# A transformer layer with looked-up experts: mixing two tiles of tokens with one load of the weights

## The edit

The tiles are renumbered: prompt tile 0, prompt tile 1, sample, prompt tiles 2 to 7. They form the groups (0), (1, 2), (3, 4), (5, 6), (7, 8). A group of two is mixed in two steps of the list (136 slots), and each piece of the input, output and query weights is loaded once for both. The stages that run for a whole group are the projections, the convolution, the scores and the searches of the picks; the mixers and the building of the indices run for lane a and then lane b. The U rows of tile i are gathered in step i+2 and its V rows in step i+3 (tile 0: U in step 1, V in steps 2 and 3), spread evenly over the 64 slots behind slot 4; the tail of tile i comes in step i+4. The weight ring is now four units of 512 KB; the 16 narrow columns of the input weights stay on the chip. The convolution is done by scalar-times-tensor instructions, block by block; the caches are loaded at the start; the projections with turned output now include the keys.

```diff
-WRING = 3
+WRING = 4
+UNIT = 1024
 RING = 10
 SLOTS = 68
+PAIR = 2 * SLOTS
 HEAD = 4
+SAMPLE = 2
+COUNT = TILES + 1
+GROUPS = [(0,), (1, 2), (3, 4), (5, 6), (7, 8)]
...
+def plan_pair():
+    plan = [[] for _ in range(PAIR)]
...
+    put("wt", 0, 1, 2)
+    put("rows", 0)
+    put("norm_mix.a", 0, 1, 2)
+    put("norm_mix.b", 4, 5, 6)
+    for j, s in enumerate((7, 9, 12, 14, 18, 20)):
+        put(f"conv_in{j}", s)
...
+    put_fox("a", 33)
+    put_gdn("a", 40)
...
+    put("wt", 68, 68, 69)
+    put("rows", 68)
+    put_gdn("b", 66)
+    put_fox("b", 67)
...
+    for j in range(4):
+        put(f"out{j}", 91 + 2 * j, 92 + 2 * j)
...
     for j in range(HP):
+        put(f"wq{j}", 103 + 2 * j)
+        put(f"scores{j}", 104 + 2 * j)
+        put(f"halves{j}", 105 + 2 * j)
...
+            put(f"pairs{j // 2}", 106 + 2 * j)
+    put("pick_gate.a", *range(121, 128))
+    put("pick_gate.b", *range(128, 135))
...
-STEPS = LAST + 4
-PLANS = [plan_first()] + [plan_front() for _ in range(1, STEPS)]
+STEPS = COUNT + 4
+PLANS = [plan_first()]
+for _s in range(1, STEPS):
+    PLANS.append(plan_pair()[0:SLOTS] if _s % 2 else plan_pair()[SLOTS:])
...
+def weighed_in(s):
+    return 0 if s == 2 else within(s - 3) if s >= 4 else None
+def u_tile(s):
+    return 0 if s == 1 else within(s - 2) if s >= 3 else None
+def tail_tile(s):
+    return within(s - 4)
+def group_in(s):
+    g = (s + 1) // 2
+    return g if g < len(GROUPS) else None
...
+def spread(items, slots, by=1):
+    n = -(-len(items) // by)
+    return [(slots[(j // by) * len(slots) // n], e) for j, e in enumerate(items)]
...
     if _s:
-        for _j in range(u_picks(_s - 1) if _s - 1 <= LAST else 0):
-            _step[HEAD + _j // 2].append(("u", _s - 1, _j))
-        for _t in (_s - 3, _s - 2):
...
+        _t = u_tile(_s)
+        if _t is not None:
+            _us = [("u", _t, j) for j in range(u_picks(_t))]
+            _placed += spread(_us, range(HEAD, SLOTS))
+        _vs = lambda t, a, b: [("v", t, j) for j in range(a, b)]
+        if _s in (2, 3):
+            _placed += spread(_vs(0, 0, 64) if _s == 2 else _vs(0, 64, P - OVER), range(HEAD, SLOTS), 2)
+        _t = within(_s - 3)
+        if _t:
...
+                _placed += spread(_vs(_t, 0, _n - OVER), range(HEAD, SLOTS), 2)
+        _t = within(_s - 4)
+        if _t is not None and _t != SAMPLE:
+            _placed += spread(_vs(_t, P - OVER, P), range(HEAD), 2)
...
-                def project(i, name, actT, rows, turned=False):
+                def project(i, name, actT, lanes, rows=P):
...
+                    if what in TURNED:
+                        for u in range(2):
+                            wt = wait_unit((i, name), u).rearrange("p (k n) -> p k n", k=DK)
                             for k in range(DK):
+                                last = pe.matmul(b[:, 256 * u:256 * u + P * lanes], wt[:, k, :],
+                                                 actT[:, k, 0:P * lanes], start=(k == 0), stop=(k == DK - 1))
+                            if u == 0:
+                                last.then_inc(S["w_half"], 1)
...
-                def pick_halves(i, h):
-                    if h % 2 == 0:
-                        v.wait_ge(*till("sc_out", i, h // 2 + 1))
-                    top16([(sc[:, m, :], sv[:, m, :], si[:, m, :]) for m in (2 * h, 2 * h + 1)], KEYS)
+                def pick_halves(g, h):
+                    v.wait_ge(*till("sc_out", g, h + 1))
+                    top16([(sc[:, l, m, :], sv[:, l, m, :], si[:, l, m, :])
+                           for l in range(len(GROUPS[g])) for m in (2 * h, 2 * h + 1)], KEYS)
```

More of the change, by code:

```diff
@@ L136, in put, with put_gdn, put_fox @@
             plan[s].append(name)
+    def put_gdn(lane, s):
+        put(f"inv0.{lane}", s, s + 1)
+        for l in range(1, LEVELS):
+            put(f"inv{l}.{lane}", s + 2 * l - 1, s + 2 * l, s + 2 * l + 1)
+        s += 2 * LEVELS
+        put(f"state.{lane}", s, s + 2, s + 3, s + 4, s + 5)
+        put(f"gdn_norm.{lane}", s + 6, s + 7)
+    def put_fox(lane, s):
+        for h in range(HB):
+            t = s + 2 * h
+            put(f"fox_s{h}.{lane}", t, t + 1, t + 2)
+            put(f"fox_o{h}.{lane}", t + 3, t + 4, t + 5)
@@ L138, in plan_front @@
     put("wt", 0, 1, 2)
-    put("idx_turn", 0, 1)
     put("rows", 0)
[L141 to L144, removed]
+    put("tail_load", 0)
+    put("norm_mix.a", 0, 1, 2)
     put("h2_sum", 3)
     put("tail_norm", 4, 5, 6)
[L147 to L151, removed]
-    for j in range(4):
-        put(f"gate{j}", 11 + j)
@@ L194, in plan_front @@
-    put("load_x", 60)
-    put("pick_gate", *range(62, 68))
+    put("norm_mix.b", 4, 5, 6)
+    for j, s in enumerate((7, 9, 12, 14, 18, 20)):
+        put(f"conv_in{j}", s)
+    put("conv0", 11)
+    put("gate0", 11)
+    put("conv1", 16)
+    put("gate1", 16)
+    put("proj0", 16, 17)
+    put("ctok.a", 18, 23, 24)
+    put("ba_f", 22)
+    put("conv2", 22)
+    put("gate2", 22)
+    put("gates", 23, 24)
+    put("fox_k0", 23)
+    put("fox_k1", 25)
+    put("gdn.a", 25, 26, 27, 28, 29)
+    put("gate3", 27)
@@ new lines, in plan_pair @@
+    put("proj1", 27, 28)
+    put("fox_q0", 28)
+    put("tail_fin", 29, 30, 31)
+    put("fox_q1", 30)
+    put("fox_keys.a", 30, 31, 32)
+    put("fox_v0", 32)
+    put("fox_v1", 34)
+    put_fox("a", 33)
+    put("g0", 36)
+    put("g1", 38)
+    put_gdn("a", 40)
+    put("h1_back", 40)
+    put("fox_norm.a", 53, 54)
+    put("mixB.a", 55, 56)
+    put("kst.a", 56, 57)
+    put("ctok.b", 57, 58, 59)
+    put("gdn.b", 59, 60, 61, 62, 63)
+    put("fox_past.b", 62, 63, 64)
+    put("mixA.a", 64, 65)
@@ L196, in plan_front @@
+    put("h1_back", 122)
+    put("pick_gate.b", *range(128, 135))
     return plan
 def plan_first():
[L201 to L205, removed]
@@ L206, in plan_first @@
-    plan = ["norm_mix"] * 3
-    for n, own in enumerate(ins):
-        plan += own + between.get(n, [])
+    plan = ["norm_mix.a"] * 3
+    for j in range(6):
+        plan += [f"conv_in{j}"] + ([f"conv{j // 2}"] if j % 2 else [])
+        if j == 3:
+            plan += ["ctok.a"]
+    plan += ["ctok.a", "ba_f", "gates", "ctok.a", "fox_k0", "gates", "gdn.a", "fox_k1", "gdn.a", "fox_q0", "gdn.a",
+             "fox_q1", "gdn.a", "fox_v0", "gdn.a", "fox_keys.a", "fox_v1", "fox_keys.a", "g0", "fox_keys.a", "g1"]
@@ new lines, in group_in, with weighed_at, tail_at @@
+def group_in(s):
+    g = (s + 1) // 2
+    return g if g < len(GROUPS) else None
+def weighed_at(i):
+    return 2 if i == 0 else i + 3
+def tail_at(i):
+    return i + 4
+def owner(s, name):
+    if name in TAIL_STAGES:
+        return tail_tile(s)
+    if name == "h1_back":
+        return within(s - 3)
+    if name == "wt":
+        return weighed_in(s)
+    if name == "rows":
+        return u_tile(s)
+    g = group_in(s)
+    if g is None or "." not in name:
+        return g
+    lane = "ab".index(name[-1])
+    return GROUPS[g][lane] if lane < len(GROUPS[g]) else None
@@ L271 @@
 for _s, _plan in enumerate(PLANS):
-    _seen = dict.fromkeys(name for own in _plan for name in own if name in PIECES and owner(_s, name) is not None)
+    _seen = dict.fromkeys(name for own in _plan for name in own
+                          if (name in PIECES or name == "ba_f") and owner(_s, name) is not None)
     ORDER += [(owner(_s, name), name) for name in _seen]
 PIECE_NO = {e: n for n, e in enumerate(ORDER)}
+UNITS = [(e, u) for e in ORDER if e[1] != "ba_f" for u in range(units_of(e[1]))]
+UNIT_NO = {(e, u): n for n, (e, u) in enumerate(UNITS)}
+HALF_NO = {e: n for n, e in enumerate(e for e, u in UNITS if u == 0 and units_of(e[1]) == 2)}
 def build(nc, t, out):
@@ L341, in build @@
         finv = sb("finv", [P, HB])
-        idx = [sb(f"idx{r}", [P, PICKS], U32) for r in range(2)]
-        gate = [sb(f"gate{r}", [P, PICKS]) for r in range(2)]
-        idxT = [sb(f"idxT{r}", [P, P], U32) for r in range(3)]
+        idx = [sb(f"idx{r}", [P, PICKS], U32) for r in range(3)]
+        gate = [sb(f"gate{r}", [P, PICKS]) for r in range(3)]
+        idxT = [sb(f"idxT{r}", [P, P], U32) for r in range(4)]
         wT = [sb(f"wT{r}", [P, P]) for r in range(2)]
@@ new lines, in build @@
+        cv = part(24, 256, "p (l m n) -> p l m n", l=2, m=HP)
+        ci = part(25, 256, "p (l m n) -> p l m n", l=2, m=HP).bitcast(U32)
+        cand = part(26, 1024, a=4)
+        work = part(30, 1024, a=4)
+        sif = part(34, 256, a=2 * HP)
+        cd = part(35, 128, a=HP).bitcast(U32)
+        cf = part(35.5, 128, a=HP)
+        ef = part(36, 256, "p (c a b) -> p c a b", c=2, a=HP)
+        eq = part(0, 2048, a=HP)
+        eq2 = part(8, 2048, a=HP)
+        tT = part(38, 1024, a=DK)
@@ L414, in till, with h1_kept @@
             return S[name], at(name, i, v)
+        def h1_kept(i):
+            l = LANE_OF[i]
+            return S[f"h1_stored{l}"], 16 * sum(LANE_OF[j] == l for j in range(i + 1))
         def bcast(ap, n):
@@ new lines, in unit_free @@
```

(135 more changed lines are left out.)

1158 lines of the change are left out of this document (580 added, 578 removed).

## The program it belongs to

```python
def layer(h, p, conv_prefix, s0, past_k, past_v, past_logf, w):
    a = rmsnorm(h, norm_mix)
    z = a @ w_in                                   # 1024 x 3600
    za_qkv, za_b, za_a, za_g, zb_qkv, zb_f = jnp.split(z, ...)
    o_a, conv_state, S = gdn_mixer(za_qkv, za_b, za_a, za_g, conv_prefix, s0, ...)   # recurrent over tiles of 128
    o_b, k_new, v_new, lf_new = fox_mixer(zb_qkv, zb_f, past_k, past_v, past_logf, ...)  # causal attention
    h = h + jnp.concatenate([o_a, o_b.astype(o_a.dtype)], axis=-1) @ w_out
    h = h + peer(rmsnorm(h, norm_ffn), peer_wq, peer_keys, peer_u, peer_v)
    gate = jax.nn.sigmoid((rmsnorm(h, norm_ple) @ w_ple_gate).astype(jnp.float32))
    h = h + ((p @ w_ple_proj).astype(jnp.float32) * gate).astype(h.dtype)
    return h, conv_state, S, k_new, v_new, lf_new

def block(xb):                                     # of peer: each token picks 8 x 16 of 16384 experts
    q = (xb @ w_q).reshape(PEER_TB, PEER_HEADS, 2, PEER_DQ // 2)
    s = jnp.einsum('thcd,cnd->thcn', q, keys32)
    sv, si = lax.top_k(s, PEER_TOPK)
    cand = sv[:, :, 0, :, None] + sv[:, :, 1, None, :]
    cv, ci = lax.top_k(cand.reshape(PEER_TB, PEER_HEADS, PEER_TOPK * PEER_TOPK), PEER_TOPK)
    ...
    a = jnp.einsum('thkd,td->thk', jnp.take(u_tab, e, axis=0), xb)
    wgt = (gate * jax.nn.gelu(a, approximate=False)).astype(xb.dtype)
    return jnp.einsum('thk,thkd->td', wgt, jnp.take(v_tab, e, axis=0))
```

## The kernel as it stood

| what | before |
|---|---|
| time, median of 3 runs (lowest to highest) | 4030.17 us (4029.24 to 4034.1) |
| the profiled execution: span from the first to the last instruction | 4021.5 us |
| TensorE / VectorE / ScalarE / GpSimd busy | 2577.1 / 2589.9 / 565.6 / 2102.2 us |
| moved by DMA | 1463.24 MB, mean 364 GB/s |
| of it gathers of U and V rows (queue q0) | 1140.99 MB |
| of it weights and most other loads (queue q1) | 301.98 MB |
| copies of a tile into PSUM for the dots, first and last start | 248.7 and 3616.4 us |

### One profiled run, no edit

The page is one execution under the profiler, slowest core; times in us unless marked ns, Lnnn a source line. Parts: engine busy times, 40 slices in busy tenths (PEclk is TensorE's granted clock), DMA queues, the critical chain, the costliest instruction groups (busy, mean ns, idle before and its releaser), DMA issues.

```text
span 4021.5 us, 42289 instructions
## 1 busy us (share of the span) xinstructions
PE 2577.1 (64%) x15157; PEld 1663.2 (41%) x15157; DVE 2589.9 (64%) x6206; ACT 565.6 (14%) x1106; POOL 2102.2 (52%) x2206
## 2 busy tenths in 40 slices
PE   6656626764776577765786478647875476445475
PEld 5656524432543344443454255325544254222021
DVE  3388885658656865777576866696665856494411
ACT  2112101101220021101220122002210121000000
POOL 0014435664566555755476456645574546546763
PEclk9778768876897789887897789879987698676577
DMA  6159959999999999999999999999999899999996
GB/s 202 50 214 369 352 203 409 410 411 344 410 411 410 395 360 412 406 412 342 413 407 409 340 413 410 410 363 389 412 375 360 332 413 410 348 348 406 409 398 267
DMA packets 390527, 1463.24 MB, mean 364 GB/s; under 512 B 64816, under 2 KB 67824, under 8 KB 355760
## 3 DMA queue, kind: packets, MB, share of 16 engines
q0 software_dynamic: 313344, 1140.99, 72.7%
q1 hardware_dynamic: 72112, 301.98, 19.0%
q10 hardware_dynamic: 4864, 17.57, 1.1%
HBM read 1446.15 MB, written 13.97 MB: 363 GB/s over the span
## 4 chain that ended last, share of the span: by engine, by line
DMA 32%; DVE 24%; PE 21%; POOL 12%; issue 8%; ACT 2%; DVEq 0%; ACTq 0%; POOLq 0%
DMA ring<-peer_v,idxT 23%; POOL ring L674 12%; DMA ring<-peer_u,idx 9%; DVE ring L1666 7%; PE ybank L1219 6%; PE abank L955 4%; PE abank L951 4%; DVE arena L1569 2%; DVE arena L1577 2%; DVE arena L1571 1%; DVE arena L1574 1%; DVE arena L1566 1%; PE bbank L1166 1%; PE abank L1078 1%; PE bbank L1141 1%
## 5 line engine op out<-in xcount | busy, mean ns | idle before, releaser
L674 POOL DMA_INDIRECT ring<-peer_u,idx x1088 | 1042.9, 959 | 1193.6 <-PE ybank L1219 484.5
L1666 DVE CUSTOM_DVE_ANT_0 ring<-ring,xn 128x1024 f32<-128x1024 f32 x1088 | 1301.9, 1218 | 564.9 <-DMA ring<-peer_u,idx 553.7
L674 POOL DMA_INDIRECT ring<-peer_v,idxT x1088 | 1050.5, 966 | 676.1 <-DVE dots L1666 409.9
L1219 PE MATMUL ybank<-ring,vst 128*32 128x512 f32 x4352 | 765.3, 783 | 895.0 <-DMA ring<-peer_v,idxT 884.3
L951 PEld LDWEIGHTS abank<-aT,wring 128*128 128x128 f32 x4608 | 570.8, 206 | 169.2 <-issue 154.0
L951 PE MATMUL abank<-aT,wring 128*128 128x128 f32 x4608 | 594.3, 292 | 59.5 <-issue 45.9
L1219 PEld LDWEIGHTS ybank<-ring,vst 128*32 128x32 f32 x4352 | 108.0, 121 | 1248.3 <-issue 1241.0
L955 PE MATMUL abank<-wring,aT 128*128 128x256 f32 (+1 forms) x1440 | 360.1, 409 | 9.7 <-DVE aT L1269 5.1
L955 PEld LDWEIGHTS abank<-wring,aT 128*128 128x128 f32 x1440 | 289.4, 205 | 108.4 <-issue 56.3
L699 ACT ACTIVATE arena<-abank 128x256 f32<-128x256 f32 (+1 forms) x180 | 69.0, 384 | 1130.8 <-PE abank L951 870.8
L955 PE MATMUL abank<-wring,arena 128*128 128x256 f32 (+2 forms) x648 | 179.4, 431 | 0.8 <-DVE arena L1271 0.8
(11 more groups left out here) (269 smaller groups left out, 2815.6 us busy)
## 6 DMA issues: line engine op xcount, KB each, us to landing
wring<-w_pieces SPq DMA_DIRECT2D x252, 1024.0 KB, 8.1
wring<-w_pieces SPq DMA_DIRECT2D x18, 1056.0 KB, 8.5
ring<-peer_u,idx POOLq DMA_INDIRECT x1088, 9.9
ring<-peer_v,idxT POOLq DMA_INDIRECT x1088, 10.0
wring<-w_pieces SPq DMA_DIRECT2D x18, 512.0 KB, 6.8
h_rows<-x ACTq DMA_DIRECT2D x8, 512.0 KB, 8.9
h<-h_rows ACTq DMA_DIRECT2D x8, 512.0 KB, 6.9
out_y_prompt<-arena ACTq DMA_DIRECT2D x8, 512.0 KB, 9.4
```

The costliest lines, as they stand in the source:

```text
L674: pool.indirect_dma_start(out=ring[:, r, :], out_offset=None, in_=t["peer_" + kind], in_offset=bass.IndirectOffsetOnAxis(ap=where, axis=0) ...
L1219: last = pe.matmul(YB[g][at_row:at_row + QUAD, :], vst[:, slot, j, :], ring[:, r, 512 * g:512 * g + 512], start=(n // q == 0), stop=(n // ...
L1666: v.tensor_tensor_reduce(out=ring[:, r, :], in0=ring[:, r, :], in1=XN[:], scale=1.0, scalar=0.0, op0=ALU.mult, op1=ALU.add, accum_out=dots ...
```

## Measured

The edit saved 3.5% of the run time.

The kernel with the change takes 3891.2 us (median of 4 runs, 3881.16 to 3895.33) where the kernel before took 4032.14 us beside it (4 runs). The ratio is 0.9646, 95% interval 0.9633 to 0.966: 3.5% faster, some 141 us.

The account below looks back on a forecast made before the run. Transfers were taken to bound the kernel nearly everywhere, except the first two steps and the picks at boundaries. The sum -270 + 160 + 80 + 30 - 30 = -30 us gave 4000 us, range 3900 to 4100.

Parts of the forecast that it names:

- fewer bytes: Input, output and query weight loads made for five groups instead of nine tiles: some 110 MB go, about 270 us at 410 GB/s.
- idle transfer: Time the moved work leaves transfers waiting, over the whole kernel: +160 + 80 + 30 - 30 us.
- the full rate: Rate of the DMA engines when full: 410 GB/s, used to price the removed weight bytes.
- the first two mixing steps: Steps 1 and 2: 550 us for the pair, 230 us idle where step 1 lost about 70, so +160 us.
- the three behind them: Steps 3 to 5: about 300 us of transfer against up to 290 us of VectorE work, 80 us more lost.
- crowded picks: Later even steps: two tiles' picks crowd 33 slots, 10 to 20 us each, +30 us in the sum.
- the light end: Light last steps, counted with the boundaries without picks: -30 us in the sum.
- The rival: Step 2, without dots, runs like tile 0 alone and even steps become VectorE's: 4080 us; chance of slower 0.32.

## Afterwards

### Why the prediction was wrong

The forecast was 4000 us (3900 to 4100), faster by 30 us; measured were 3891.2 us beside 4032.14 us, faster by 141 us. The direction was right, and so was the mechanism: fewer bytes against idle transfer, 270 us against 240. Two steps of the sum failed: the idle transfer was sized too large, and the full rate of the transfers was taken as fixed though the change raised it.

**The main cause of the gain is the weight traffic that is gone.** With 104 weight pieces in the old kernel cut to a sliver and nothing else touched, 108 MB fewer, the kernel took 3868.95 us beside 4023.22 us: 154 us less, more than the whole change brought. What the change adds beside that is a second gain of some 41 to 50 us that it did not aim at, from where its gather buffers lie, and a loss of some 57 us in its order of work and all else.

**The idle transfer time was taken too large.** The forecast was 240 us more of it: 160 in the first two mixing steps, 80 in the three behind them, 30 for crowded picks, less 30 in the light end. Idle transfer here is length x (1 - rate / full rate) of each stretch. The fair comparison is the new kernel with its gather buffers moved 64 bytes off, as its full rate is then the old 410 GB/s. It has 149 us more than the kernel before: 113 in the first two mixing steps, 42 in the three behind them, 27 less in all the rest, and 21 more in step 0, which was not forecast (270 us instead of 248). As built, with 420 GB/s, it is 193 us: 118, 55, 4 less, and 24. So the first two steps were mis-sized most. The forecast put them at 550 us with 230 idle, against about 70 in the old step 1; they took 527 us with 213 idle, and the old step 1 has 95. The step without dots took 233 us with transfers at 192 GB/s, while VectorE was busy for 135 us and TensorE for 166. So no engine fills it, as expected; that the chain of the mixing holds it is in keeping with this, but argued.

**The full rate was taken as fixed, and it moved.** The sum priced the bytes at 410 GB/s, for before and after alike. The profile after has 420 GB/s in full stretches. The cause is where the gather buffers lie: the change resized other tensors, and the buffers moved from byte 184128 of each partition to 186880, a multiple of 512. With the old kernel's buffers alone moved to a multiple of 512 it took 3973.21 us beside 4023.22 us, and a full stretch ran at 420 GB/s. With the new kernel's buffers moved 64 bytes off, the full stretches fell to 410 GB/s and its ratio to the kernel before rose from 0.9646 to 0.9748, some 41 us. A multiple of 128 alone gave nothing (ratio 1.0). The Trainium skill, "DMA: Bandwidth & Descriptors", section "How a descriptor splits into AXI transactions", gives a rule that points the same way: the first 256 B transaction of a transfer that does not start at a multiple of 256 B starts at the boundary below, and the bytes before the start are fetched unused. It states it of reads, and the runs show an effect for 4 KB writes into SBUF without telling 256 from 512. Two estimates from that page for a row of 4 KB that starts 64 bytes above a boundary: 17 transactions for 16, 6%, or, by its beats of 32 B, 130 for 128, 1.6%. The trace shows 2.4% (420 against 410 GB/s), and the measurement decides. The forecast had no term for this at all. Without it the kernel took 3920.41 us, 101 us less by the ratio of 0.9748. That lies inside the forecast range, but it is still more than three times the gain forecast.

**The bytes were priced as if nothing stood behind them.** 270 us for about 110 MB is right for the transfers alone (105.35 MB / 410 GB/s = 257 us), but not for the kernel: in the old order a like cut of 108 MB, 264 us of transfer, brought 154 us. Idle transfer rose by 106 us: 28 in step 1, where VectorE was busy for 288 of 329 us already, 4 in step 0, and some 75 in steps 2 to 8, about half of them while the picks end on VectorE: in a step's last 50 us the rate had been 324 GB/s, and with fewer bytes it was 283. The step of 431 us became 410, where it lost 33 us of transfer. So of the idle time that the forecast charged to the new order, some 106 us appear with the cut alone. All else that the change does adds about 57 us in time once the bytes and the place of the buffers are taken out.

**The crowded picks came where they were forecast, but cost nothing net.** Near the end of step 6 VectorE is busy for 118 of 120 us and the rate falls to 327 GB/s. Steps 6 and 8, with two tiles' picks, took 400 and 432 us, step 7, without, 383, and the ones that only gather 336 and 337. These three mixing steps have 112 us of idle transfer, and the last four mixing steps before had 108, as each of them ended in picks too; the end of the kernel has some 7 us less. Forecast were 30 more and 30 less.

**The rival did not come.** The other side rested on a mixing step without dots that runs like tile 0 alone, and on VectorE holding the even steps, for 4080 us. Tile 0 alone takes 270 us at 127 GB/s; the step without dots, the second half of two tiles, took 233 us at 192 GB/s. VectorE does hold the end of step 6 (156 of its last 160 us), but not the step (318 of 400 us).

What stays open: how the 57 us divide between step 0, the early steps, the picks and the rest, since no run took one of them away alone; the traces show only that step 0, which nothing overlaps, is 22 us longer. When the 56 V rows of step 3 were gathered in step 2 instead, steps 1 and 2 took 21 us longer and step 3 25 us less, and the time stayed (ratio 0.9663 instead of 0.9646, intervals overlapping). The weight buffers moved too, from 158784 to 170496, from 64 above a multiple of 256 to a multiple of 512. That was not tried alone. But the rate in full stretches of mostly gathers followed the gather buffers in both kernels, at either place of the weight buffers.

### What to carry to other kernels

When traffic is cut in a kernel that is bound by transfer, price it by step and ask what holds the step next: here 264 us of transfer were worth 154 us, as the steps had stretches of VectorE work that do not shrink with it. Count the idle time of the old kernel by the same rule as that of the new one. Look at the start address of the buffers that take most of the traffic before and after any change of the layout: a pad of 192 bytes was worth 1.3% here, and a comparison of two kernels with different layouts holds such a term unseen. A full rate that differs between two profiles of alike traffic is its sign.

### What the runs showed of the hardware

- In stretches of mostly 4 KB gathers into SBUF (about 90% of the bytes) the rate was 410 to 411 GB/s with the gather buffers 64 bytes above a multiple of 256, and 420 GB/s with them at a multiple of 512, in both kernels. The DMA engines' busy share reads 1.03 in either case, so the share does not show it; the GB/s do.
- In mixing steps, which carry more weights and have short dips, the mean rate was lower at the same place of the buffers: steps 5 and 7 of the kernel after ran at 406 and 412 GB/s with a share of 1.01 and 1.02. In the old kernel the stretch of step 2 read 410 GB/s at 64 bytes above a multiple of 256, 408 GB/s at 128 above, and 416 GB/s at a multiple of 512.
